# Sums of squares for four RMS norms: GpSimd adds the tiles, one matmul adds the partitions

## What was changed

In the norms A, B, F and R the first square of a chunk is written in float32 into the tile that will hold rs. GpSimd adds the squares of tiles 1 to 7, which ScalarE still writes to the two bf16 buffers, to that sum (acA, acB, acF, acR); the last addition writes the total as bf16 over the last square. TensorE then sums over the partitions with one matmul instead of eight. A buffer is free for ScalarE when GpSimd has added it (for the one with the total, when the matmul has read it); the waits that guarded the writing of rs now stand before the first square. The estimated times in PLAN of these and of some neighbouring operations are moved. The squaring of the relu, on VectorE, is as it was.

```diff
     for k in range(8):
         put(0.8 * k, "sqA", 0, k)
-        put(0.8 * k + 2.5, "ssA", 0, k)
+        if k:
+            put(0.8 * k + 1.2, "acA", 0, k)
...
-    put(9.0, "rsA", 0, 0)
+    put(8.6, "ssA", 0, 0)
+    put(9.6, "rsA", 0, 0)
...
                 if i >= 56:
-                    put(end + 0.05, "sqF", s, i - 56)
-                    put(end + 3.6, "ssF", s, i - 56)
+                    put(end + 0.55, "sqF", s, i - 56)
+                    if i > 56:
+                        put(end + 0.55, "acF", s, i - 56)
+                    if i == 63:
+                        put(end + 3.6 + 1.5, "ssF", s, 0)
...
-                put(end - 1.0, "pre", c, i)
-                put(end + 0.2, "xh", c, i)
+                put(end - 1.2, "pre", c, i)
+                put(end + 0.05, "xh", c, i)
...
-                put(u + 3.4, "ln2", c, i)
+                put(u + 2.9, "ln2", c, i)
                 put(u + 4.1, "st1", c, i)
-                put(u + 5.6, "exp3", c, i)
+                put(u + 6.1, "exp3", c, i)
...
                 put(u + 10.3, "sqR", c, i)
-                put(u + 12.8, "ssR", c, i)
+                if i:
+                    put(u + 12.8, "acR", c, i)
                 if i == 7:
-                    put(u + 12.7, "rsR", c, 0)
+                    put(u + 12.7 + 1.5, "ssR", c, 0)
+                    put(u + 12.7 + 2.0, "rsR", c, 0)
...
-                put(end + 0.2, "woe", c, i)
+                put(end + 0.7, "woe", c, i)
                 put(end + 1.1, "sqB", c, i)
-                put(end + 2.6, "ssB", c, i)
+                if i:
+                    put(end + 2.6, "acB", c, i)
...
-                def add_square(bank, kind, c, i):
+                def add_partitions(bank, kind, c):
-                    n = SQ_NO[kind, c, i]
-                    e.wait_ge(a_sq, n + 1)
-                    e.matmul(bank[:], lhsT=mean1024[:], rhs=sq[n % NSQ][:], start=(i == 0), stop=(i == 7)).then_inc(p_ss, 1)
+                    n = SQ_NO["ac" + kind[2:], c, 7]
+                    e.wait_ge(g_ac, n + 1)
+                    e.matmul(bank[:], lhsT=mean1024[:], rhs=sq[n % NSQ][:], start=True, stop=True).then_inc(p_ss, 1)
...
                 def square(kind, c, i, src):
-                    n = SQ_NO[SQUARES[kind], c, i]
+                    n = SQ_NO["ac" + kind[2:], c, i]
                     if n >= NSQ:
-                        e.wait_ge(p_ss, n + 1 - NSQ)
+                        last = SQ_STEP[n - NSQ]
+                        if last[2] == 7:
+                            e.wait_ge(p_ss, SS_NO["ss" + last[0][2:], last[1], 0] + 1)
+                        else:
+                            e.wait_ge(g_ac, n + 1 - NSQ)
                     act(sq[n % NSQ][:], src, AF.Square).then_inc(a_sq, 1)
...
                     elif kind == "sqB":
                         e.wait_ge(v_wo, 8 * c + i + 1)
-                        square(kind, c, i, X[c % 3][:, i, :])
+                        if i == 0:
+                            e.wait_ge(v_ysC, 4 * c + 4)
+                            act(rsB[:], X[c % 3][:, i, :], AF.Square).then_inc(a_sqB0, 1)
+                        else:
+                            square(kind, c, i, X[c % 3][:, i, :])
...
+                    elif kind in ("acA", "acB", "acF", "acR"):
+                        n = SQ_NO[kind, c, i]
+                        total = {"A": rsA, "B": rsB, "F": rsF, "R": rsR}[kind[2]]
+                        if i == 1:
+                            e.wait_ge({"A": a_sqA0, "B": a_sqB0, "F": a_sqF0, "R": a_sqR0}[kind[2]], c + 1)
+                        else:
+                            e.wait_ge(g_ac, SQ_NO[kind, c, i - 1] + 1)
+                        e.wait_ge(a_sq, n + 1)
+                        out = sq[n % NSQ] if i == 7 else total
+                        e.tensor_tensor(out=out[:], in0=total[:], in1=sq[n % NSQ][:], op=ALU.add).then_inc(g_ac, 1)
```

More of the change, by code:

```diff
@@ L138, in program_order @@
                 if i >= 56:
-                    put(end + 0.05, "sqF", s, i - 56)
-                    put(end + 3.6, "ssF", s, i - 56)
+                    put(end + 0.55, "sqF", s, i - 56)
[3 more added lines that the diff above has]
+                        put(end + 3.6 + 1.5, "ssF", s, 0)
                 if i % 16 in MLP_NEXT:
-                    put(end + 0.1, "ldW", s, i)
+                    put(end + 1.05, "ldW", s, i)
                     for k in MLP_NEXT[i % 16]:
@@ L145, in program_order @@
                         if s == 0 and n < 16:
-                            put(end + 9.0, "keepW", 0, n)
+                            put(end + 9.2, "keepW", 0, n)
             elif kind == "gel":
@@ L174, in program_order @@
                             put(end + 9.3 + 1.7 * k, "sqA", c + 1, k)
-                            put(end + 11.5 + 1.7 * k, "ssA", c + 1, k)
-                        put(end + 26.0, "rsA", c + 1, 0)
+                            if k:
+                                put(end + 11.0 + 1.7 * k, "acA", c + 1, k)
+                        put(end + 26.0 + 1.5, "ssA", c + 1, 0)
+                        put(end + 26.0 + 2.0, "rsA", c + 1, 0)
             elif kind == "gc":
@@ L185, in program_order @@
                 put(end + 2.5, "cy", c, i)
-                put(end + 3.4, "csq", c, i)
+                put(end + 3.7, "csq", c, i)
                 if i == 3:
-                    put(end + 4.8, "ssC", c, 0)
+                    put(end + 5.1, "ssC", c, 0)
                     put(end + 5.8, "rsC", c, 0)
@@ L200, in program_order @@
                     put(end + 0.1, "ldO", c, 0)
-                    put(end + 4.0, "rsB", c, 0)
+                    put(end + 4.0 + 1.5, "ssB", c, 0)
+                    put(end + 4.0 + 2.0, "rsB", c, 0)
                     for k in range(8):
@@ L205, in program_order @@
         if s >= 0:
-            put(base + 4.0, "rsF", s, 0)
+            put(base + 4.0 + 1.5, "rsF", s, 0)
             for k in range(8):
-                put(base + 5.6 + 0.9 * k, "fin", s, k)
+                put(base + 5.9 + 0.9 * k, "fin", s, k)
                 if k % 2:
-                    put(base + 6.6 + 0.9 * k, "store", s, k // 2)
+                    put(base + 6.9 + 0.9 * k, "store", s, k // 2)
         for m in range(4):
@@ L221 @@
 PLAN = program_order()
-SQUARES = {"sqA": "ssA", "sqB": "ssB", "sqF": "ssF", "sqR": "ssR"}
-SQ_NO = {(SQUARES[kind], c, i): n for n, (kind, c, i) in enumerate(p for p in PLAN if p[0] in SQUARES)}
-assert list(SQ_NO) == [p for p in PLAN if p[0] in SQUARES.values()]
+SQ_NO = {("ac" + kind[2:], c, i): n for n, (kind, c, i) in enumerate(p for p in PLAN if p[0] in ("sqA", "sqB", "sqF", "sqR") and p[2])}
+SQ_STEP = list(SQ_NO)
+assert SQ_STEP == [p for p in PLAN if p[0] in ("acA", "acB", "acF", "acR")]
+SS_NO = {p: n for n, p in enumerate(p for p in PLAN if p[0] in ("ssA", "ssB", "ssF", "ssR"))}
 def build():
@@ L299, in build @@
         a_sq, a_csq = sem("a_sq"), sem("a_csq")
+        a_sqA0, a_sqB0, a_sqF0, a_sqR0 = (sem(f"a_sq{n}0") for n in "ABFR")
         a_rsA, a_rsB, a_rsF, a_rsR, a_rsC = (sem("a_rs" + n) for n in "ABFRC")
@@ L308, in build @@
         g_pre, g_his, g_hst, g_y = sem("g_pre"), sem("g_his"), sem("g_hst"), sem("g_y")
-        g_prA, g_hsA = sem("g_prA"), sem("g_hsA")
+        g_prA, g_hsA, g_ac = sem("g_prA"), sem("g_hsA"), sem("g_ac")
         def mix_in(n):
@@ L421, in _ @@
                     if kind == "ssA":
-                        if i == 0 and c > 0:
+                        if c > 0:
                             e.wait_ge(a_lru, 9 * (8 * c - 1) + 2)
-                        add_square(banks[3], kind, c, i)
+                        add_partitions(banks[3], kind, c)
                     elif kind == "ssB":
-                        if i == 0:
-                            e.wait_ge(a_rsR, 2 * c + 1)
-                        add_square(banks[4], kind, c, i)
+                        e.wait_ge(a_rsR, 2 * c + 1)
+                        add_partitions(banks[4], kind, c)
                     elif kind == "ssR":
-                        if i == 0 and c > 0:
+                        if c > 0:
                             e.wait_ge(a_rsB, 2 * c - 1)
-                        add_square(banks[4], kind, c, i)
+                        add_partitions(banks[4], kind, c)
                     elif kind == "ssF":
-                        if i == 0:
-                            e.wait_ge(a_rsC, 2 * min(c + 1, NC - 1) + 1)
-                        add_square(banks[2], kind, c, i)
+                        e.wait_ge(a_rsC, 2 * min(c + 1, NC - 1) + 1)
+                        add_partitions(banks[2], kind, c)
                     elif kind == "ssC":
@@ L546, in _ @@
                         e.wait_ge(d_x[c % 3][i // 2], 16 * (c // 3 + 1))
-                        square(kind, c, i, X[c % 3][:, i, :])
+                        if i == 0:
+                            if c >= 3:
+                                e.wait_ge(v_fin, 8 * (c - 2))
+                            elif c > 0:
+                                e.wait_ge(v_hnA, 8 * c)
```

(33 more changed lines are left out.)

## What the kernel has to compute

```python
def rmsnorm(x, g):
    y = x * lax.rsqrt(jnp.mean(x * x, axis=-1, keepdims=True) + EPS)
    return y * g

# x: (8, 4096, 1024) float32
h = rmsnorm(x, norm_mix_g)                                   # norm A
gate_b, gate_c, v, x_r, g = split(h @ w_in)                  # 512, 512, 512, 1024, 1024
y_conv = gate_b * causal_dwconv(gate_c * v, conv_w)
xr = causal_dwconv(x_r, rnn_conv_w) + rnn_conv_b
y_rnn = rg_lru(xr, ...) * gelu(g)
y = concat[rmsnorm(y_conv, g_norm_conv), rmsnorm(y_rnn, g_norm_rnn)]   # norms C and R
x = x + y @ w_out
h = rmsnorm(x, norm_mlp_g)                                   # norm B
x = x + square(relu(h @ w_mlp_in)) @ w_mlp_out
out = rmsnorm(x, final_norm_g)                               # norm F
```

## Baseline

| | |
|---|---|
| median of three runs | 1729.04 us |
| the profiled execution | 1729.99 us, span of its slowest core 1728.5 us |
| TensorE busy | 1570.2 us, 91% of the span, 6931 matmuls |
| VectorE busy | 1012.1 us, 59% |
| ScalarE busy | 882.4 us, 51% |
| GpSimd busy | 174.4 us, 10% |
| matmuls over the mean tile (L417) | 253 on record, median 380 ns |
| squares of the norms A, B, F (s_sq<-s_x) | 192, mean 627 ns |
| squares of the norm R (s_sq<-s_gl) | 64, mean 630 ns |

### Profiler output for the unedited kernel

How to read it: one execution, slowest core, us unless ns; L and a number is a source line. 1 busy time by engine, 2 the same in 40 slices (tenths; PEclk the granted TensorE clock), 3 DMA queues, 4 the chain that set the end, 5 groups by cost and what they waited for, 6 DMA issues and landing times.

```text
span 1728.5 us, 24686 instructions; the slowest of 8 cores (1720.0 to 1728.5 us)
## 1 busy us (share of the span) xinstructions
PE 1570.2 (91%) x6931; PEld 691.2 (40%) x7072; DVE 1012.1 (59%) x1414; ACT 882.4 (51%) x1509; POOL 174.4 (10%) x354
## 2 busy tenths in 40 slices
PE   4557899899999999899998999999998999989997
PEld 1222344444434444344443444344443444434443
DVE  1466376746766377654767457663766547674444
ACT  3674566436662376625664366623766246632212
POOL 1121022100110011100111001100111001110000
PEclk9788999999999999999999999999999999999998
DMA  9997679966432474434733464333744356331632
GB/s 189 202 212 206 197 169 224 223 207 214 159 127 111 140 227 147 146 133 166 238 113 132 146 187 179 123 122 124 242 147 147 110 178 187 114 138 55 215 126 97
DMA packets 43331, 281.63 MB, mean 163 GB/s; under 512 B 4928, under 2 KB 4928, under 8 KB 13120
## 3 DMA queue, kind: packets, MB, share of 16 engines
q1 hardware_dynamic: 39456, 252.78, 42.8%
q0 software_dynamic: 3744, 27.26, 10.0%
HBM read 263.25 MB, written 44.04 MB: 178 GB/s over the span
## 4 chain that ended last, share of the span: by engine, by line
PE 44%; ACT 17%; DVE 14%; issue 13%; DMA 7%; POOL 4%; ACTq 1%; DVEq 0%; POOLq 0%; SPq 0%; another core or an unknown queue 0%
PE bank L521 14%; PE bank L509 10%; PE bank L488 10%; PE bank L456 7%; ACT s_tr L527 7%; DVE s_acc L664 4%; DMA s_fring<-wf 4%; POOL s_gl L823 3%; DVE s_acc L707 3%; DMA ws<-s_fring 3%; PE bank L417 2%; DVE s_ti L703 2%; ACT s_acc L527 2%; ACT s_rt L527 2%; DVE s_z L756 2%
## 5 line engine op out<-in xcount | busy, mean ns | idle before, releaser
L521 PE MATMUL bank<-s_z,s_fring 128*128 128x512 bf16 x1997 | 478.6, 383 | 42.7 <-DVE s_z L756 32.3
L509 PE MATMUL bank<-s_hTb,s_fring 128*128 128x512 bf16 x2005 | 463.4, 379 | 10.9 <-DVE s_x L762 7.5
L456 PE MATMUL bank<-s_hTa,s_mring 128*128 128x512 bf16 x1639 | 395.7, 384 | 23.9 <-DMA s_mring<-wf 11.1
L521 PEld LDWEIGHTS bank<-s_z,s_fring 128*128 128x128 bf16 x2048 | 200.9, 98 | 297.8 <-issue 72.1
L756 DVE TENSOR_TENSOR s_z<-s_rt 128x512 bf16<-128x512 f32 x256 | 198.1, 783 | 201.0 <-ACT s_rt L527 201.0
L509 PEld LDWEIGHTS bank<-s_hTb,s_fring 128*128 128x128 bf16 x2048 | 198.9, 98 | 250.5 <-issue 14.1
L527 ACT ACTIVATE s_sq<-s_x 128x512 bf16<-128x512 f32 x192 | 119.3, 627 | 344.8 <-DVE s_x L747 207.6
L762 DVE TENSOR_TENSOR s_x<-bank,s_x 128x512 f32<-128x512 f32 x256 | 172.1, 686 | 196.2 <-PE bank L521 189.0
L456 PEld LDWEIGHTS bank<-s_hTa,s_mring 128*128 128x128 bf16 x1664 | 163.0, 99 | 227.7 <-issue 41.5
L527 ACT ACTIVATE s_rt<-bank 128x512 f32<-128x512 f32 x256 | 150.4, 592 | 151.1 <-PE bank L509 120.4
L664 DVE SCALAR_TENSOR_TENSOR s_acc<-s_xh,s_pv,s_acc 128x512 f32<-128x512 f32 x192 | 144.3, 751 | 110.1 <-ACT s_acc L527 61.5
(11 more groups left out here) (58 smaller groups left out, 1054.8 us busy)
## 6 DMA issues: line engine op xcount, KB each, us to landing
s_fring<-ws SPq DMA_DIRECT2D x112, 1024.0 KB, 6.8
s_mring<-ws SPq DMA_DIRECT2D x70, 1024.0 KB, 7.4
s_fring<-wf POOLq DMA_DIRECT2D x20, 1024.0 KB, 18.8
ws<-s_fring SPq DMA_DIRECT2D x20, 1024.0 KB, 15.2
s_x<-x SPq DMA_DIRECT2D x32, 512.0 KB, 13.0
y<-s_x SPq DMA_DIRECT2D x32, 512.0 KB, 5.0
s_mring<-wf POOLq DMA_DIRECT2D x6, 1024.0 KB, 36.8
ws<-s_mring SPq DMA_DIRECT2D x6, 1024.0 KB, 26.8
```

What stands on the lines that cost most here:

```text
L456: mm = e.matmul(banks[pos % 2][:], lhsT=wv[:, k, k0:k0 + 128], rhs=hTa[:, k, :], start=(k == 0), stop=(k == 7))
L509: mm = e.matmul(bank[:], lhsT=wv[:, k, f0:f0 + 128], rhs=hTb[:, k, :], start=(k == 0), stop=(k == 7))
L521: mm = e.matmul(bank[:], lhsT=wv[:, f % 4, j * 128:(j + 1) * 128], rhs=zb[:, f, :], start=(f == 0), stop=(f == 7))
```

## Timing with the edit

The edit cost 1.8% of the run time.

The changed kernel takes 1762.24 us, the median of three runs, against 1729.04 us. The ratio is 1.0184, with a 95% interval of 1.0161 to 1.0208. The forecast was 1694 us.

A forecast was written before the change was run, and what follows sets the result against it. TensorE was taken to bound the kernel over most of the span. 1729 - 44 (matmuls gone) + 9.5 (4.5 later norm ends, 3 head, 2 lost filler) gave about 1694 us, range 1678 to 1718 us.

The forecast's parts named there:

- 224 matmuls at 0.217 us give 44 us: Norms' matmuls on TensorE: 224 removed at 0.217 us free 48.7 us; 4.6 us at chunk 0 buy nothing, leaving 44 us.
- GpSimd is 90% idle, so 311 us of additions show only as latency: On GpSimd: 224 additions at about 1.39 us, 311 us, fit an engine 90% idle; each norm only ends about 1.4 us later.
- Each norm ends one addition later, 4.5 us where nothing overlaps, and 2 us for waits that lose their filler: Chunk 0's norms R and B and the final norm cost about 1.5 us each, 4.5 us; steady waits losing filler, 2 us.
- The wait for the first weights hides most of the head; 3 us: Program head: GpSimd's additions need 9.7 us after x and seven loads; the 9.5 us weight wait hides most, leaving 3 us.
- The rival, ScalarE held by its two buffers, with 1774 us: In 32 norms, in-order GpSimd holds ScalarE's two square buffers by two additions each: 89 us exposed, 1774 us; slower had 0.12.

## Looking back

### Why the prediction was wrong

The forecast was 1694 us and the kernel takes 1762.24 us, a ratio of 1.0184. The main cause is that GpSimd's additions, by what they read, slow VectorE down, and that TensorE then waits for VectorE's z, the squared relu. With the additions replaced by memsets, which only write and hold GpSimd nearly as long (busy 404.0 against 443.0 us), with every wait kept, the kernel took 1733.52 us (1.0032), 1.52% or 26 us less, and TensorE's wait for z fell from 76.6 to 50.6 us; and the kernel before with spare additions that nobody waits for took 1763.78 us (1.0210). Laid one upon the other, each run's ratio to the kernel before times 1729 us (the intervals are about 2 to 4 us to either side, so the steps of 1.0 and 3.8 us are not clear of them; lags are the estimated times in PLAN):

| step | time beside before | this step |
|---|---|---|
| only the 224 matmuls taken away | -26.3 us | -26.3 us |
| the norm's new order, first square into the tile of rs | -7.4 us | +18.9 us |
| moved lags of the other operations | -3.6 us | +3.8 us |
| additions over 32 of 512 columns | -2.6 us | +1.0 us |
| GpSimd held for the whole length, writing only | +5.5 us | +8.1 us |
| the additions as they are, reading two tiles | +31.8 us | +26.3 us |

The forecast had 44 us of gain and 9.5 us of cost. Measured are 26.3 us of gain and, in the other five steps, 58.1 us of cost, of which the reads are the largest.

- **224 matmuls at 0.217 us give 44 us.** This term was mis-sized. The matmuls went, but taken alone from the kernel before they bought 26.3 us. TensorE was busy 95% of the steady stretch, and part of the removed work had filled time in which it would have waited: its idle time rose by 15 us; its wait for the tiles of the recurrence (xrb) went from 32.3 to 40.4 us, that for the convolution's tile (yc) from 4.4 to 18.0 us. The mean granted clock was 0.97 against 0.98; what that cost was not priced. The share of busy time gave the price of a matmul, not how many of them ended a wait.
- **GpSimd is 90% idle, so 311 us of additions show only as latency.** This is the step that failed most, because it left VectorE out. Beside GpSimd's additions, VectorE's instructions with two tensor operands in SBUF take longer: the squared relu 1.12 us beside them and 0.69 us beside an idle GpSimd, 877 instead of 783 ns in the mean of all, the convolution's taps 1024 instead of 771 ns, all of VectorE 1063.9 instead of 1012.1 us for the same 1414 instructions. The last z of a group of MLP units comes late, TensorE's wait for z goes from 32.3 to 76.6 us, and around a wait of 5.87 us the granted clock was 0.80 and 0.85 in two windows of 10 us. With memsets in place of the additions z took 782 ns in the mean and the wait for it was 50.6 us; the 18.3 us above 32.3 are not the reads', since without any addition, in the change's order, it was 50.9 us. The Trainium skill, in "SBUF — State Buffer", section "Who interferes with whom", says that a VectorE instruction with two SBUF inputs contends with a GpSimd instruction that reads SBUF and not with one that only writes it; the runs here agree: z took 1.12 us in the mean beside additions and 0.69 us beside memsets. The trace of before already held it: the relu's squares had a median of 692 ns and a longest of 1777 ns, and all 28 of more than 1 us ran beside one of GpSimd's 64 multiplies of the recurrence's output.
- **Each norm ends one addition later, 4.5 us where nothing overlaps, and 2 us for waits that lose their filler.** This was too small. The norm's new order cost 18.9 us even when no addition stood in it, and GpSimd's length 8.1 us more, most of it at the head (the first output projection came at 150.41 us with the memsets and at 144.72 us with additions over 32 columns). The 18.9 us lie mostly in the steady chunks, 2.2 us in each, which the forecast had taken as covered by other units. What in the new order costs them, the later mean matmul, the later rs (the norm's factor) or the first square's place and waits, stays open.
- **The wait for the first weights hides most of the head; 3 us.** This was too small as well. The first projection starts 10.3 us later, at 35.57 instead of 25.30 us. The additions can begin only behind GpSimd's loads, at 18.50 us, and follow each other at 1.36 us, the length and the hand-over; the mean matmul came at 27.93 us, and VectorE's eight multiplies came on top.
- **The rival, ScalarE held by its two buffers, with 1774 us.** It came near the time by another road. ScalarE's squares wait 49.3 us for GpSimd to free the buffers, in norms A and F, but they wait 41.5 us in the run with memsets too, which took 1733.52 us, and before the change they waited 52.2 us for TensorE to free them. The hold is real and isn't the main cause; that 1774 us is near the measured time is chance.
- **The lags.** With the estimated times of the other operations put back, the whole change took 1764.57 us: they aren't to blame, and the 3.8 us in the table hold only without the additions.

### What to carry to other kernels

An idle GpSimd isn't free room: what its reads cost can be read from VectorE before the change, by comparing the median of a VectorE instruction with its length beside what GpSimd already does (0.69 against 1.12 us here), and from whether its operands lie in SBUF or in PSUM. Work taken from a busy TensorE is worth what is left after the waits that it had filled; taking it away alone, with nothing in its place, prices that in one run (26 of 49 us here). Where two engines contend, spare work that nobody waits for separates the contention from the chain.

### What was not expected of the hardware

GpSimd's addition of 128x512 took 1.16 us beside an idle VectorE and up to 1.67 us beside a busy one, so both engines pay. Two memsets of 0.52 us each, writing the same tile, left VectorE's total at 1010.8 us (1012.1 us before). A tensor-by-scalar multiply of the convolution, which has one tensor operand, took 1.50 us beside GpSimd's multiply and 0.48 us in the median: two tensor operands are not the whole condition.
